# A decoder trunk on 8 cores: another order of token blocks at the start, and the norm weight spread by TensorE

**Trace summary.** One profiled execution on the slowest core, in us unless ns is written; L12 is line 12 of the kernel. 1 busy time (PEld: TensorE's weight loads), 2 busy tenths in 40 slices (PEclk: granted clock), 3 DMA queues, 4 the chain that ended last, 5 costly groups with the idle time before them and its releaser, 6 DMA issues.

```text
span 429.4 us, 6808 instructions; the slowest of 8 cores (424.4 to 429.4 us)
## 1 busy us (share of the span) xinstructions
PE 401.6 (94%) x2696; PEld 375.8 (88%) x2696; DVE 286.5 (67%) x457; ACT 201.4 (47%) x359; POOL 71.0 (17%) x61
## 2 busy tenths in 40 slices
PE   0899999999999999998999999999999999999964
PEld 0699999997989888887999999999999999998742
DVE  0688160587856636564888883789469895688854
ACT  3566331573616334452456533654245564464552
POOL 3111020020201800009522220322021220000010
PEclk9999999999999999999999999999999999999998
DMA  7983050452613416046013210121104125008771
GB/s 158 317 278 99 3 148 2 133 169 89 161 39 98 108 41 196 2 107 189 0 50 104 93 50 1 53 95 50 49 2 148 49 99 148 2 11 258 242 268 54
DMA packets 12596, 44.70 MB, mean 104 GB/s; under 512 B 1666, under 2 KB 1667, under 8 KB 12564
## 3 DMA queue, kind: packets, MB, share of 16 engines
q1 hardware_dynamic: 12564, 44.26, 33.7%
HBM read 43.73 MB, written 0.52 MB: 103 GB/s over the span
## 4 chain that ended last, share of the span: by engine, by line
PE 71%; DVE 14%; issue 5%; DMA 5%; ACT 3%; POOL 0%; SPq 0%; POOLq 0%; ACTq 0%; DVEq 0%
PE ps L1205 12%; PE ps L1207 12%; PE ps L1206 12%; PE ps L1238 6%; PE ps L1240 6%; PE ps L1239 5%; DVE n_lo L866 5%; PE ps L1161 5%; PE ps L1327 3%; PE ps L1219 2%; DMA gates<-in_norm_w 2%; ACT n_hi L681 2%; PE ps L1279 2%; PE ps L1256 2%; DMA raw_w<-in_w_out 1%
## 5 line engine op out<-in xcount | busy, mean ns | idle before, releaser
L1205 PE MATMUL ps<-u_hl,t_hi 128*128 128x346 f32 (+1 forms) x384 | 125.7, 327 | 1.0 <-DVE k_flat L963 1.0
L1207 PE MATMUL ps<-u_hl,t_lo 128*128 128x346 f32 (+1 forms) x384 | 123.4, 321 | 0.0
L1206 PE MATMUL ps<-u_hl,t_hi 128*128 128x346 f32 (+1 forms) x384 | 123.2, 321 | 0.0
L866 DVE TENSOR_TENSOR n_lo<-raw_w,n_hi 128x1024 fp32r<-128x1024 f32 (+1 forms) x56 | 71.7, 1304 | 19.1 <-ACT n_hi L681 19.1
L1044 DVE SCALAR_TENSOR_TENSOR region<-region,par 128x346 f32<-128x346 f32 (+1 forms) x108 | 77.0, 713 | 9.1 <-ACT region L810 6.4
L636 POOL TENSOR_TENSOR t_lo<-raw_w,t_hi 128x1024 fp32r<-128x1024 f32 x16 | 39.9, 2499 | 216.2 <-ACT t_hi L681 216.2
L1205 PEld LDWEIGHTS ps<-u_hl,t_hi 128*128 128x128 f32 x384 | 72.2, 188 | 1.7 <-DVE k_flat L963 1.3
L1206 PEld LDWEIGHTS ps<-u_hl,t_hi 128*128 128x128 f32 x384 | 72.2, 188 | 0.1
L1207 PEld LDWEIGHTS ps<-u_hl,t_lo 128*128 128x128 f32 x384 | 72.3, 188 | 0.0
L1238 PE MATMUL ps<-n_hi,u_hl 128*128 128x256 f32 (+3 forms) x240 | 69.9, 291 | 1.5 <-DVE n_lo L866 1.3
L1240 PE MATMUL ps<-n_hi,u_hl 128*128 128x256 f32 (+3 forms) x240 | 68.6, 286 | 0.0
(11 more groups left out here) (208 smaller groups left out, 530.9 us busy)
## 6 DMA issues: line engine op xcount, KB each, us to landing
raw_w<-w_chunks SPq DMA_DIRECT2D x54, 512.0 KB, 3.8
raw_w<-in_w_out SPq DMA_DIRECT2D x16, 512.0 KB, 5.2
region<-seq SPq DMA_DIRECT2D x8, 512.0 KB, 11.1
raw_w<-w_wide SPq DMA_DIRECT2D x2, 544.0 KB, 13.7
gates<-in_norm_w SPq DMA_DIRECT2D x1, 512.0 KB, 8.4
gates<-seq SPq DMA_DIRECT2D x1, 512.0 KB, 8.2
convs<-in_final_norm_w SPq DMA_DIRECT2D x1, 512.0 KB, 9.0
out<-convs SPq DMA_DIRECT2D x2, 256.0 KB, 2.2
```

The lines of the kernel that those rows point to most:

```text
L866: eng.tensor_tensor(lo, raw, hi.bitcast(F32), ALU.subtract).then_inc(unit_lo, 1)
L1205: eng.matmul(dst[:, 0:cb - ca], hi, u_hi[:, k, ca:cb], start=k == 0, stop=False)
L1206: eng.matmul(dst[:, 0:cb - ca], hi, u_lo[:, k, ca:cb], start=False, stop=False)
L1207: ins = eng.matmul(dst[:, 0:cb - ca], lo, u_hi[:, k, ca:cb], start=False, stop=k == KD - 1)
```

**Starting point.**

| what | before |
|---|---|
| time, median of 3 runs | 432.69 us (432.06 to 434.1) |
| span of the profiled execution, slowest core (core 4) | 429.4 us |
| spans of the eight cores | 424.4 to 429.4 us |
| TensorE busy, whole span | 401.6 us, 94% |
| TensorE busy in 0 to 12 / 20 to 75 us | 0.32 of 12.00 / 54.7 of 55 us |
| DMA in 0 to 12 / 12 to 30 us | 171 / 310 to 341 GB/s |
| norm weight to 128 partitions (512 KB), issue to landing | 8.45 us |
| one 128x1024 block: square and its sum / mean / power | 1.06 + 0.19 / 0.15 / 0.55 us |
| scaling / eight transposes / high part / low part | 1.28 / 0.87 to 1.07 / 1.02 / 1.22 us |
| low part of a 128x1024 chunk on GpSimd (tiles of K, x, B) | 2.4 to 2.5 us |
| distance of the V matmuls, 15.9 to 18.4 us / after 18.7 us | 0.21 / 0.12 us |

**Reference program.**

```python
h = jnp.concatenate([meta, x], axis=1)              # (1, 16 + 1024, 1024)
u = rmsnorm(h, norm_w[layer])                       # x * rsqrt(mean(x*x) + eps) * w
proj = jnp.einsum('bld,de->ble', u, w_in[layer])
(q, k, v, g_attn, c_b, c_c, c_h, g_conv, z, xbc, dt) = jnp.split(proj, IN_SPLIT_POINTS, axis=-1)
y_attn = diff_attention_branch(q, k, v, ...) * jax.nn.silu(g_attn)
y_conv = short_conv_branch(c_b, c_c, c_h, ...) * jax.nn.silu(g_conv)
y_ssm = ssd_branch(z, xbc, dt, ...)
y = jnp.concatenate([y_attn, y_conv, y_ssm], axis=-1)
h = h + jnp.einsum('ble,ed->bld', y, w_out[layer])
out = rmsnorm(h, final_norm_w)[:, N_META:]
```

**Change tried.** The meta block moves from the first place of the block order to the last (`X_ORDER`). The norm weight is loaded as one row; TensorE spreads it over the partitions by two matmuls with a row of ones, and VectorE copies it out. Both V units go block by block, unit 0 and unit 1 of a block one after the other, where all nine pieces of unit 0 came before those of unit 1. The first block is scaled, transposed and split in two halves of 512 columns, and the first V chunk's low part is taken by GpSimd. K tile 0 comes ahead of q. The core of the diff:

```diff
-XBUFS = 5
-SPLITS_AT = {0: 2, 4: 3, 5: 4}
+X_ORDER = (1, 2, 3, 4, 5, 6, 7, 8, 0)
+X_AT = {b: i for i, b in enumerate(X_ORDER)}
+X_HOME = (0, 1, 2, 3, 4, 0, 1, 2, 0)
+XBUFS = max(X_HOME) + 1
...
...
 assert [t for (k, t), _ in chunk_list() if k == "tile"] == list(range(len(TILES)))
+def low_on_pool(kind, n, half):
+    return (kind, n, half) == ("V", 0, 0)
...
     s = Plan()
-    for name, arg in (("x_load", 0), ("x_load", 1), ("norm_load", 0), ("load", 0), ("x_load", 2), ("load", 1), ("x_load", 3),
-                      ("x_load", 4), ("load", 2), ("load", 3), ("params_load", 0)):
+    for name, arg in (("x_load", 0), ("norm_load", 0), ("load", 0), ("x_load", 1), ("load", 1), ("load", 2), ("load", 3),
+                      ("x_load", 2), ("x_load", 3), ("x_load", 4), ("params_load", 0)):
         s.add(name, arg)
     s.limit = 0
-    for r in range(-2, CH + 1):
-        if 0 <= r < CH:
-            s.add("x_turn", r)
-            if r + XBUFS < CH:
-                s.add("x_load", r + XBUFS)
-            s.add("x_high", r)
-        if r < 0:
-            s.add("x_square", r + 2)
-            s.add("x_mean", r + 2)
-        if 0 <= r + 1 < CH:
-            s.add("x_scale", r + 1)
-        if 0 <= r < CH:
-            s.add("x_low", r)
-        if r in SPLITS_AT:
-            s.limit = SPLITS_AT[r]
-            s.splits()
-        if 2 <= r + 2 < CH:
-            s.add("x_square", r + 2)
-            s.add("x_mean", r + 2)
-        if r >= 1:
-            s.piece("V", 0, r - 1, ("unit", 0), r == CH)
-    s.limit = len(s.chunks)
-    s.at(2, ("lam", 0))
-    s.at(4, ("lam_out", 0))
-    for b in range(CH):
-        s.piece("V", 1, b, ("unit", 1), b == CH - 1)
+    s.add("norm_rows")
+    s.add("x_square", 0)
+    s.add("x_mean", 0)
+    s.add("x_scale", 0)
+    s.add("split", 0)
+    s.add("x_turn", 0)
+    s.add("x_high", 0)
+    s.add("x_low", 0)
+    s.add("split", 1)
+    s.split = 2
+    for i in range(CH):
+        if i == 0:
+            s.add("x_square", 1)
+            s.add("x_mean", 1)
+        s.piece("V", 0, i, ("unit", 0), i == CH - 1)
+        if i == 0:
+            s.add("split", 2)
+            s.add("x_scale", 1)
+            s.add("split", 3)
+            s.split = 4
+        if i + 1 < CH:
+            s.add("x_turn", i + 1)
+            if i + 5 < CH:
+                s.add("x_load", i + 5)
+            if 2 <= i < 6:
+                s.add("load", i + 2)
+            s.add("x_high", i + 1)
+            s.add("x_low", i + 1)
+        if i + 2 < CH:
+            s.add("x_square", i + 2)
+            s.add("x_mean", i + 2)
+            s.add("x_scale", i + 2)
+        if i == 3:
+            s.at(1, ("lam", 0))
+            s.at(4, ("lam_out", 0))
+        if i == CH - 2:
+            s.limit = len(s.chunks)
+        s.piece("V", 1, i, ("unit", 1), i == CH - 1)
     for slots, job in ((2, ("dt", 0)), (3, ("dt_end", 0)), (4, ("dt_end", 1)), (9, ("dt_end", 2)), (12, ("dt_sums", 0))):
         s.at(slots, job)
-    s.at(2, ("q_turn", 0))
     for kind, n in MAIN[2:]:
         if kind == "K":
-            jobs = [(1, ("scores", (n, 0))), (3, ("scores", (n, 1))), (4, ("mix", n)), (6, ("turn_a", n)), (7, ("values", n))]
+            at = (1, 3, 4, 6, 7) if n else (4, 6, 7, 9, 10)
+            jobs = [(at[0], ("scores", (n, 0))), (at[1], ("scores", (n, 1))), (at[2], ("mix", n)), (at[3], ("turn_a", n)), (at[4], ("values", n))]
             if n == HEADS - 1:
                 jobs += [(8, ("o_mean", 0)), (10, ("attn_turn", 0))]
             s.tile(kind, n, jobs)
...
         else:
+            if (kind, n) == ("q", 1):
+                s.at(1, ("q_turn", 0))
...
                 elif step == "norm_load":
-                    eng.dma_start(norm_row[:, :], norm_w[0, :].partition_broadcast(P)).then_inc(norm_in, 16)
+                    eng.dma_start(norm_row[0:1, :], norm_w).then_inc(norm_in, 16)
...
             for step, a in STEPS:
-                if step == "split" and CHUNKS[a][0][0] == "tile":
+                if step == "split" and a in POOL_LOWS:
+                    (which, n), half = CHUNKS[a]
+                    raw, hi, lo = chunk_views(a)
+                    eng.wait_ge(unit_hi, 2 * n + half + 1)
+                    eng.tensor_tensor(lo, raw, hi.bitcast(F32), ALU.subtract).then_inc(unit_lo_pool, 1)
+                elif step == "split" and CHUNKS[a][0][0] == "tile":
...
-                    eng.activation(z_tok[0:n, :], x_buf[a % XBUFS][0:n, :], ACT.Square, accum_out=ss[0:n, a:a + 1]).then_inc(x_sq, 1)
+                    eng.activation(z_tok[0:n, :], x_buf[X_HOME[a]][0:n, :], ACT.Square, accum_out=ss[0:n, a:a + 1]).then_inc(x_sq, 1)
                 elif step == "x_high":
-                    ca, cb = token_cols(a)
+                    ca, cb = token_cols(X_ORDER[a])
+                    src = u_ps[a % 2].rearrange("p (k n) -> p k n", k=KD)[:, :, 0:cb - ca]
+                    if a == 0:
+                        eng.wait_ge(x_tr_first, 1)
+                        eng.copy(u_hi[:, 0:HK, ca:cb], src[:, 0:HK, :]).then_inc(u_hi_first, 1)
                     eng.wait_ge(x_tr, a + 1)
-                    eng.copy(u_hi[:, :, ca:cb], u_ps[a % 2].rearrange("p (k n) -> p k n", k=KD)[:, :, 0:cb - ca]).then_inc(u_hi_ok, 1)
...
                     eng.tensor_tensor(lo, raw, hi.bitcast(F32), ALU.subtract).then_inc(unit_lo, 1)
+                elif step == "norm_rows":
+                    for n in range(2):
+                        eng.wait_ge(norm_pe, n + 1)
...
                 elif step == "x_scale":
-                    n = rows_of(a)
-                    x = x_buf[a % XBUFS][0:n, :]
+                    n = rows_of(X_ORDER[a])
+                    x = x_buf[X_HOME[a]][0:n, :]
                     eng.wait_ge(x_rs, a + 1)
                     if a == 0:
-                        eng.wait_ge(norm_in, 16)
-                    eng.scalar_tensor_tensor(x, x, rs[0:n, a:a + 1], norm_row[0:n, :], ALU.mult, ALU.mult).then_inc(x_n, 1)
+                        eng.wait_ge(norm_ok, 2)
+                        eng.scalar_tensor_tensor(x[:, 0:HALF], x[:, 0:HALF], rs[0:n, 0:1], norm_row[0:n, 0:HALF], ALU.mult, ALU.mult).then_inc(x_n_first, 1)
+                    at = slice(HALF if a == 0 else 0, D)
+                    eng.scalar_tensor_tensor(x[:, at], x[:, at], rs[0:n, a:a + 1], norm_row[0:n, at], ALU.mult, ALU.mult).then_inc(x_n, 1)
...
         def _(eng):
+            eng.wait_ge(consts, 2)
+            eng.wait_ge(norm_in, 16)
+            for n in range(2):
+                eng.matmul(norm_ps[n], ones[0:1, :], norm_row[0:1, n * HALF:(n + 1) * HALF], start=True, stop=True).then_inc(norm_pe, 1)
...
                 if step == "x_turn":
-                    n = rows_of(a)
-                    eng.wait_ge(x_n, a + 1)
+                    n = rows_of(X_ORDER[a])
+                    if a == 0:
+                        eng.wait_ge(x_n_first, 1)
+                    else:
+                        eng.wait_ge(x_n, a + 1)
                     for k in range(KD):
-                        ins = turn(u_ps[a % 2][:, k * P:k * P + n], x_buf[a % XBUFS][0:n, k * P:(k + 1) * P], n)
+                        if a == 0 and k == HK:
+                            ins.then_inc(x_tr_first, 1)
+                            eng.wait_ge(x_n, 1)
+                        ins = turn(u_ps[a % 2][:, k * P:k * P + n], x_buf[X_HOME[a]][0:n, k * P:(k + 1) * P], n)
                     ins.then_inc(x_tr, 1)
...
+                        b = X_ORDER[part] if kind == "V" else OWN
+                        at = X_AT[b]
                         r = rows_of(b)
                         ca, cb = token_cols(b)
                         w = UWX if u == WIDE_UNIT else UW
                         hi, lo = (weights(u, x)[:, 0:KD * w].rearrange("p (k n) -> p k n", k=KD) for x in (0, 1))
-                        eng.wait_ge(u_hi_ok, b + 1)
-                        part_ok = freed["s"] if b % 2 == 0 else freed["t1"]
-                        eng.wait_ge(part_ok, b // 2 + 1)
+                        first = kind == "V" and (n, part) == (0, 0)
+                        if first:
+                            eng.wait_ge(u_hi_first, 1)
+                            eng.wait_ge(u_lo_first, 1)
                         for k in range(KD):
+                            if k == (HK if first else 0):
+                                eng.wait_ge(u_hi_ok, at + 1)
+                                part_ok = freed["s"] if at % 2 == 0 else freed["t1"]
+                                eng.wait_ge(part_ok, at // 2 + 1)
                             if k % HK == 0:
-                                eng.wait_ge(unit_lo, 2 * u + k // HK + 1)
+                                eng.wait_ge(*low_count(CHUNK_OF[("unit", u), k // HK]))
```

(99 more changed lines are left out.)

**Estimate beforehand.** TensorE was taken to bound the kernel. Later transposes +1.2 us, the meta block's transposes +0.4, slow pace about 1, K tile 0 ahead of q some 0.6 back: +2.0 us, so 434.6 us, range 430.8 to 437.5.

**After the run.** The kernel now needs 3.8% more time.

The kernel became slower: 448.98 us (447.68 to 449.82) against 432.38 us before (431.46 to 434.1), a ratio of 1.0376 with a 95% interval of 1.0338 to 1.0414; by the ratio that is 16.3 us. The profiled execution took 448.7 us; its slowest core, core 3, spans 446.9 us, 17.5 us more than the 429.4 us of before.

The account below looks back on a forecast made before the run.

Parts of the forecast that it names:

- K tile 0 ahead of q: In the order of units after V, K tile 0 going first was to give back some 0.6 us of waits.
- the first V matmul: At the kernel's start, V was to start near 11.5 us instead of 15.33 us.
- The clock after the waits: Behind the first V piece, the idle stretch may send TensorE back to the slow pace, about 1 us.
- The gap behind the first V piece: TensorE waits about 4.2 us before block two's transposes, which start near 20.8 us against 19.62: +1.2 us.

**Why the prediction was wrong.**

The forecast was 434.6 us, slower by 2.0 us, with a range up to 437.5; measured were 448.98 us, 16.3 us slower. The direction was right; the size failed in two steps, and one of them had the wrong sign. Of the 14.3 us between the two, K tile 0 ahead of q is 8.2 us (a gain of 0.6 forecast, a loss of 7.6 measured). In the terms of the forecast's sum the first V matmul, 4.4 us later than forecast, is most of the rest.

**Main cause.** Two places in the list of steps leave TensorE without work, and behind each its clock is slow for a while. With K tile 0 ahead of q the change lost 7.6 us: with only q put back ahead, the ratio to the kernel before fell from 1.0376 to 1.0200. With the second block's scaling behind the first V piece it lost 7.2 us: with only that scaling and the splits beside it moved ahead, the ratio fell to 1.0209. With both mended it was 1.0041, so the two are nearly the whole loss.

**K tile 0 ahead of q: the step that failed outright.** It was forecast to give back 0.6 us of waits. I looked at the 0.4 us wait that the old order had and not at what the tile did there. The weights of V, q and cc share two buffers, so cc's splits can start only when the first q unit is done. Before, the second q unit and the 11.5 us of the tile's matmuls lay between that and cc's first matmul; after, only the second q unit, 2.8 us. ScalarE's copy of 0.37 us and two casts of 2.0 us together, and VectorE's two low parts, are longer than that, and steps of the dt chain (VectorE's work on 144 columns for the state-space scan) stood ahead of the low parts in VectorE's queue. TensorE waited 2.2 us for cc's weights and 2.0 us for q's low part. With the dt steps moved two slots earlier the waits were 1.3 and 1.1 us and the time 3.5 us shorter: a little less than half of this loss is VectorE's queue, the rest is the order.

**The clock after the waits: missed here, right at the start.** After the 4.0 us without a matmul, from 21.4 to 25.4 us, the granted clock read 0.50 until 28.2 us, 1.2 GHz instead of 2.4; 2.8 us of work at half pace, so 1.4 us against the 1 us forecast. (The first V piece's matmuls stood 0.21 us apart at a reading of 1.00, so the reading does not show the slow pace of the start.) That one of two gaps of 2.2 and 2.0 us, at 102 and 108 us, would do the same was not thought of. On the slowest core the clock fell behind the second and was at 0.50 from 110 to 120 us (24 instructions from 115 to 120 us, where the kernel before has some 35 in such a stretch). Of the 8.3 us by which that core fell further behind between 102 and 123 us, the two waits are 4.2 us and most of the rest is this. With q ahead again the slowest core had no such stretch. The Trainium skill's page "TensorE: Matmul & The Clock Gate" (What's actually happening) says that the throttled state is the default and that activity releases it; the trace agrees in so far as the slowest core's clock fell twice up to 400 us, each time behind a gap (4.0 and 2.0 us).

**The gap behind the first V piece: right.** ScalarE's copy and cast and VectorE's low part and scaling, one behind the other, were summed to 4.2 us, and TensorE was without a matmul for 4.0 us. What it cost was more than the gap: with the scaling and splits moved ahead the time fell by 7.2 us, as the slow clock behind the gap and some of the later waits went with it.

**The first V matmul: off by 4.4 us.** It was forecast for 11.5 us and came at 15.96 us, later than the 15.33 us of before, so that the start gained nothing to set against the gap. Two things were missed, some 2.9 us together; the rest is spread over the norm row and the steps behind the first half. First, the mean of the first block stands behind the two copies of the norm row in VectorE's queue, so the scaling began at 10.46 us, 0.8 us after the second copy, though the sum of squares was there at 6.2 us. Second, the first half scaling took 2.82 us instead of the 0.74 us of the second half, because the first V low part, moved to GpSimd to spare VectorE, ran at the same time. With that low part back on VectorE the scaling took 0.75 us and the transposes began at 11.06 instead of 13.42 us. The Trainium skill's page "SBUF — State Buffer" (SBUF: two separate sides) has the rule: VectorE instructions with two inputs from SBUF and GpSimd instructions that read SBUF share a port pair that one of them locks for its whole instruction. The trace agrees: the scaling began at 10.46 us, 0.08 us behind GpSimd's 2.35 us instruction, and ended 0.55 us behind its end. In the time of the whole kernel the clash was worth nothing that could be measured once both places in the list were mended: ratio 1.0041 with it and 1.0031 without, with overlapping intervals.

**What stays open.** The rest of the change (meta block last, the norm row spread by TensorE, interleaved V units, first block in halves) is not faster than the kernel before: with both places mended and the first low part back on VectorE the ratio was 1.0031 (1.0005 to 1.0057), though V ended 0.9 us sooner on the slowest core. What takes that back was not tested. In the one trace TensorE of that core waited 1.8 us at K tile 0, and its clock read 0.50 from 92 to 95 and from 102 to 108 us.

**What to carry to other kernels.**

Before a stage is moved ahead of another, ask what ran under it: a long run of matmuls that needs no new weights covers the splits of the next unit, and with two weight buffers the splits can't be started any earlier. Where engines follow one list of steps, the first pass through a loop is the place to look for gaps: write down, for each engine, what stands ahead of the step that the next engine waits for. A gap on TensorE costs itself and can cost a slow clock behind it, here some 1.4 us behind a gap of 4.0 us.

**What the runs showed of the hardware.**

Behind which gap the clock falls, and for how long, differs between the cores of one execution. After the change TensorE waited 2.2 us for cc's weights on every core. On core 2 the clock fell behind that wait, read 0.50 from 104 to 106 us and was at 1.00 again from 107 us on; the wait for q's low part was then 1.1 us, and the clock stayed at 1.00. On core 3 it stayed at 1.00 behind the first wait; the second was 2.0 us, and behind it the clock read 0.52 and 0.50 in 110 to 115 and 115 to 120 us. Their spans were 439.5 and 446.9 us, and the slowest core sets the time. Windows of core 2 (window; length, busy us and instructions of PE, PEld, DVE, ACT, POOL; granted clock; DMA share, GB/s):

```profile
103.00:104.00 1.00, 1.00 (x8) 1.00 (x7) 0.90 (x4) 0.00 (x0) 0.00 (x0) 0.62 0.98 369
104.00:105.00 1.00, 1.00 (x6) 1.00 (x6) 0.90 (x4) 0.00 (x0) 0.00 (x0) 0.50 1.08 156
105.00:106.00 1.00, 1.00 (x6) 1.00 (x6) 1.00 (x2) 0.00 (x0) 0.00 (x0) 0.50 0.56 229
106.00:107.00 1.00, 1.00 (x9) 1.00 (x7) 1.00 (x2) 0.37 (x2) 0.00 (x0) 0.68 0.45 184
107.00:108.00 1.00, 1.00 (x11) 1.00 (x11) 0.47 (x2) 0.99 (x2) 0.00 (x0) 1.00 0.87 184
```

The instruction count follows the clock: 6 matmuls in a microsecond at 0.50, 11 at 1.00. Spreading a row of 1,024 numbers by TensorE was not cheap either: its matmuls took 3.75 us and the two copies 0.69 us each, though it ended earlier than the 512 KB load did before (8.97 + 0.69 us against 10.16 us, 1.71 + 8.45).
